# Hyena filters and turns of x ahead of the first slab, and fourteen outputs of u worked k tile by k tile

## The edit

Fourteen outputs of u, in place of ten, are worked k tile by k tile; their whole units, now twenty-one, are asked for one slab earlier each. The filters take 128 rows: the forward and backward halves of the third layer are stacked, so that one product gives their sum and another, with a sign on half of the rows, their difference, and the window is applied to those directly. The spectra and all eight turns of x stand ahead of the first slab in TensorE's order, and the window and the transform's constants are loaded ahead of the ring. Eight tiles of the slab before are held back to run behind the sum of the next. The slabs stay at four k tiles each.

```diff
 LOWS = 640


-NU = 10
+NU = 14
 FOUR = NU // 2
 WHOLE = 3 * FOUR
...
 FIRST = halves([("w_in", i) for i in range(NU)])
+SIZES = (4, 4, 4, 4)
+SLABS = [range(sum(SIZES[:i]), sum(SIZES[:i + 1])) for i in range(len(SIZES))]
+AHEAD = 8
+
+
+def front_units(i):
+
+    return KT * SIZES[i] // 4


 def ring_plan():

-    plan = halves([("ada", q, j) for q in range(4) for j in range(8)])
+    plan = [("first", i, n) for i in range(len(SLABS)) for n in range(front_units(i))]
     plan += FIRST[WHOLE:]
     w = [("w_in", o) for o in range(NU, 16)]
     w += [("w_in", 48 + o) for o in range(8)]
...
         e.dma_start(PVT[:, :], d["pv"]).then_inc(*loaded["pv"]("pv"))
         e.dma_start(zT, d["zT"]).then_inc(*loaded["z"]("zT"))
         e.dma_start(w1, d["filt_w1_2"]).then_inc(*loaded["z"]("w1"))
-        e.dma_start(w2, d["filt_w2_2"]).then_inc(*loaded["z"]("w2"))
+        e.dma_start(w2, d["filt_w2"]).then_inc(*loaded["z"]("w2"))
+        e.dma_start(w3, d["filt_w3"]).then_inc(*loaded["w3"]("w3"))
         e.dma_start(RES[:, :, :], d["x"]).then_inc(*loaded["x"]("x"))
+        e.dma_start(win, d["window"]).then_inc(*loaded["win"]("win"))
+        e.dma_start(CS, d["dft"]).then_inc(*loaded["cs"]("cs"))
         e.dma_start(IDN[:, :], d["ident"]).then_inc(*loaded["id"]("id"))
         for n, kind in enumerate(PLAN):
             if n >= RING:
                 m = n - RING
                 w.wait_ge(*(lo[UNIT_OF[m]] if m in UNIT_OF else adv[m]))
-            src = (d["ada"][kind[1], kind[2]] if kind[0] == "ada" else d[kind[0]][kind[1]])
-            e.dma_start(W[:, n % RING, :], src[:, kind[-1] * 1024:(kind[-1] + 1) * 1024]).then_inc(*landed[n % RING](n))
-            if n == 12:
-                e.dma_start(w3, d["filt_w3_2"]).then_inc(*loaded["w3"]("w3"))
-            if n == 14:
-                e.dma_start(win, d["window"]).then_inc(*loaded["win"]("win"))
-            if n == 30:
-                e.dma_start(CS, d["dft"]).then_inc(*loaded["cs"]("cs"))
+            if kind[0] == "first":
+                src = d["ada_first"][n]
+            else:
+                src = d["ada"][kind[1] - 4, kind[2]] if kind[0] == "ada" else d[kind[0]][kind[1]]
+                src = src[:, kind[-1] * 1024:(kind[-1] + 1) * 1024]
+            e.dma_start(W[:, n % RING, :], src).then_inc(*landed[n % RING](n))


     def pool(e):
         w = Waits(e)
         for u in range(WHOLE):
-            n = KT * (u // FOUR + 1) + 2 * (u % FOUR)
+            n = KT * (u // FOUR) + 2 * (u % FOUR)
             w.wait_ge(*landed[n % RING][n])
             if u >= len(WU):
                 w.wait_ge(*mm["unit", u - len(WU)])
...
+        def first_sum(i):
+
             w.wait_ge(*sv["one"])
-            w.wait_ge(*adv[ADA_END[s]])
-            if 0 < s < 4:
-                w.wait_ge(*md[s - 1])
-            for i in range(8):
-                m = mul(b[:, c + i:c + i + 1], ACC[:, s % 2, i * P:(i + 1) * P], ONE[:, 0:1], s >= 4 or (s, i) == (0, 0), True)
-            m.then_inc(*red(s))
+            w.wait_ge(*adv[FIRST_END[i]])
+            if i:
+                w.wait_ge(*md["f", i - 1])
+            for j in range(2 * SIZES[i]):
+                c = 2 * SLABS[i].start + j
+                m = mul(MODB[:, c:c + 1], ACC[:, i % 2, j * P:(j + 1) * P], ONE[:, 0:1], c == 0, True)
+            m.then_inc(*red(("f", i)))

         def columns(n, last=False):
...
                 if names:
                     m.then_inc(*mm(*names))

-        def first_tiles(u):
-
-            for t in range(8 * u, 8 * u + 8):
+        def first_tiles(begin, end):
+
+            for t in range(begin, end):
                 kt, o = divmod(t, NU)
                 b, begins, ends = bank_of(("u", o))[:, o % 2 * S:(o % 2 + 1) * S], t < NU and o % 2 == 0, kt == KT - 1
                 whi, wlo, names = columns(P)
-                if u < WHOLE:
+                if t < 8 * WHOLE:
                     w.wait_ge(*hx[kt])
                     m = mul(b, whi, xt_[kt], begins, False)
                 else:
...
             w.wait_ge(*loaded["z"]["w2"])
             if i:
                 w.wait_ge(*sl["sine", 0])
-            mul(b[0:64, 0:S], l, r, True, True).then_inc(*flp("layer", ("layer", i)))
+            mul(b[0:P if i else 64, 0:S], l, r, True, True).then_inc(*flp("layer", ("layer", i)))

         def filters():
             for n in range(4):
                 tb, ch = divmod(n, 2)
-                l = fs[:, 1, tb * P:(tb + 1) * P]
+                at = slice(tb * P, (tb + 1) * P)
                 w.wait_ge(*sl["sine", 1])
+                w.wait_ge(*sv["fz"])
                 w.wait_ge(*loaded["w3"]["w3"])
-                b, old = misc.take(("pf", n), fv, ("a", n))
+                b, old = misc.take(("ps", n), fv, ("s", n))
                 w.wait_ge(*old)
-                mul(b, l, w3[:, ch * 512:(ch + 1) * 512], True, True).then_inc(*flp(("f", n)))
-                b, old = misc.take(("pb", n), fv, ("b", n))
+                mul(b, fs[:, 1, at], w3[:, chunk(ch)], True, True).then_inc(*flp(("s", n)))
+                b, old = misc.take(("pd", n), fv, ("d", n))
                 w.wait_ge(*old)
-                mul(b, l, w3[:, 1024 + ch * 512:1024 + (ch + 1) * 512], True, True).then_inc(*flp(("b", n)))
+                w.wait_ge(*sl["minus"])
+                mul(b, fs[:, 3, at], w3[:, chunk(ch)], True, True).then_inc(*flp(("d", n)))
                 yield
             for n in range(8):
                 a, f, ch = n // 4, n // 2 % 2, n % 2
                 b, old = misc.take(("kf", n), sl, ("kf", n))
                 w.wait_ge(*old)
-                w.wait_ge(*fv["pq", 3])
+                w.wait_ge(*fv["d", 3])
                 w.wait_ge(*loaded["cs"]["cs"])
                 for tb in range(2):
                     m = mul(b, CS[:, a, tb, f * P:(f + 1) * P], pq[:, a, tb, ch * 512:(ch + 1) * 512], tb == 0, tb == 1)
...
         flt, xt = filters(), x_turns()
         layer(0, w1, zT)
-        layer(1, w2, fs[:, 1, :])
-        for n in range(START + 1):
-            if n in SLAB_ENDS:
-                ada_sum(SLAB_ENDS[n])
-            if n in X_STEPS:
-                next(xt)
-            if n in FILTER_STEPS:
-                next(flt)
-            if n in FIRST_AT:
-                first_tiles(FIRST_AT[n])
-            if n - 1 in UNIT_OF:
-                first_tiles(UNIT_OF[n - 1])
+        layer(1, w2, fs[0:64, 1, :])
+        for kind in FRONT:
+            next(xt if kind == "x" else flt)
+        w.wait_ge(*cp["x", 7])
+        w.wait_ge(*sl["kf", 7])
+        at = 0
+        for i, kts in enumerate(SLABS):
+            before = max(at, NU * kts.start - AHEAD)
+            first_tiles(at, before)
+            first_sum(i)
+            at = NU * kts.start
+            first_tiles(before, at)
+        first_tiles(at, NU * KT)
         assert next(flt, None) is None and next(xt, None) is None
         misc = Ring(MB, BANK)
-        misc.until = [(eu, ("u", NU - 1)), (md, 3), (sl, ("kf", 7)), (sl, ("kf", 7))]
+        misc.until = [(eu, ("u", 9)), (eu, ("u", 11)), (eu, ("u", 13)), (md, ("f", len(SLABS) - 1))]


         def lru():
...
                 w.wait_ge(*adv.last())
                 stt(acc, W[:, n % RING, :], SM[:, k:k + 1], acc, ALU.mult, ALU.add).then_inc(*adv(n))

+        def first_entry(n):
+
+            _, q, unit = PLAN[n]
+            c = 256 * SIZES[q]
+            acc = ACC[:, q % 2, 0:c]
+            w.wait_ge(*landed[n % RING][n])
+            w.wait_ge(*sl["c"])
+            if unit == 0 and q >= 2:
+                w.wait_ge(*red["f", q - 2])
+            for i in range(1024 // c):
+                k, src = 1024 // c * unit + i, W[:, n % RING, c * i:c * (i + 1)]
+                last = [n] if (i + 1) * c == 1024 else []
+                if k == 0:
+                    ts(acc, src, SM[:, k:k + 1], None, ALU.mult).then_inc(*adv(*last))
+                else:
+                    w.wait_ge(*adv.last())
+                    stt(acc, src, SM[:, k:k + 1], acc, ALU.mult, ALU.add).then_inc(*adv(*last))
+
         def feed(upto):
             while done["entry"] < len(PLAN):
                 n = done["entry"]
...
         filter_arg(0)
         filter_arg(1)
+        w.wait_ge(*sl["sine", 1])
+        e.memset(fs[64:P, 1, 0:1], 0.0).then_inc(*sv("fz"))

         def filters():
             for n in range(4):
                 tb, ch = divmod(n, 2)
-                c = slice(ch * 512, (ch + 1) * 512)
                 w.wait_ge(*loaded["win"]["win"])
-                w.wait_ge(*fv.last())
-                w.wait_ge(*flp["f", n])
-                tt(tmp[:, 0, :], BANK["pf", n], win[:, tb, c], ALU.mult).then_inc(*fv(("a", n)))
-                w.wait_ge(*flp["b", n])
-                tt(tmp[:, 1, :], BANK["pb", n], win[:, tb, c], ALU.mult).then_inc(*fv(("b", n)))
-                if tb == 0:
-                    w.wait_ge(*fv.last())
-                    e.memset(tmp[0:1, 1, :], 0.0).then_inc(*fv())
-                w.wait_ge(*fv.last())
```

(218 more changed lines are left out.)

## The computation

```python
c_act = jax.nn.silu(c)
mod = (c_act @ ada_w[l] + ada_b[l])[:, None, :]          # 2048 x 12288
sh1, sc1, g1, sh2, sc2, g2 = jnp.split(mod, N_MOD, axis=-1)
h = modulate(rms_norm(x, norm1_g[l]), sh1, sc1)          # h * (1 + sc1) + sh1
proj = h @ w_in[l] + b_in[l]
u, lru_gate, q, k, v, mix_gates = jnp.split(proj, SPLITS, axis=-1)
u = causal_depthwise_conv(u, conv_w[l], conv_b[l])
...
# second block: the filters of the long convolution
h = jnp.sin(fr1 * (z @ w1 + b1))
h = jnp.sin(fr2 * (h @ w2 + b2))
h = h @ w3                                               # 256 x 64 times 64 x 2048
h = h.reshape(L, 2, HYENA_WIDTH) * window[:, None, :]
h_fwd, h_bwd = h[:, 0], h[:, 1]
k2 = jnp.concatenate([h_fwd, jnp.zeros((1, HYENA_WIDTH), f32), h_bwd[1:][::-1]], axis=0)
kf = jnp.fft.rfft(k2, n=n, axis=0)
```

## Baseline

| | |
|---|---|
| time, median of 3 | 2759.12 us (2757.67 to 2760.12) |
| the profiled execution's own time | 2760.08 us |
| its span | 2758.0 us |
| TensorE busy | 2687.8 us, 97% |
| VectorE, ScalarE busy | 1896.0 us (69%), 1331.0 us (48%) |
| HBM read | 592.15 MB |
| mean granted TensorE clock | 0.997 |

### Its profile

How to read it: one execution, slowest core, us unless ns; L and a number is a source line. 1 busy time by engine, 2 the same in 40 slices (tenths; PEclk the granted TensorE clock), 3 DMA queues, 4 the chain that set the end, 5 groups by cost and what they waited for, 6 DMA issues and landing times.

```text
span 2758.0 us, 34064 instructions
## 1 busy us (share of the span) xinstructions
PE 2687.8 (97%) x13356; PEld 2257.0 (82%) x13356; DVE 1896.0 (69%) x2519; ACT 1331.0 (48%) x1885; POOL 23.3 (1%) x47
## 2 busy tenths in 40 slices
PE   4999999999999999999999999999999999999998
PEld 3788888888888788888888888887878888888886
DVE  7878677788886665554555477778577757765775
ACT  2267666544444644344434465554454434443443
POOL 0100000000000000000000000000000000000000
PEclk9999999999999999999999999999999999999999
DMA  9964667799987687555555555543545555555553
GB/s 365 373 240 161 209 199 250 254 330 363 332 279 261 204 266 232 191 191 191 191 191 191 191 183 184 178 138 131 197 164 195 192 196 187 190 191 193 187 192 130
DMA packets 161767, 598.58 MB, mean 217 GB/s; under 512 B 18215, under 2 KB 18376, under 8 KB 160264
## 3 DMA queue, kind: packets, MB, share of 16 engines
q1 hardware_dynamic: 156632, 571.51, 61.1%
q0 software_dynamic: 4976, 24.91, 2.4%
HBM read 592.15 MB, written 4.19 MB: 216 GB/s over the span
## 4 chain that ended last, share of the span: by engine, by line
PE 88%; DVE 5%; DMA 2%; ACT 2%; issue 2%; SPq 0%; POOL 0%; DVEq 0%; ACTq 0%
PE PS L670 86%; DMA W<-in_ada 2%; DVE ACC L1943 2%; DVE WL L1940 1%; ACT WH L1294 1%; DVE G L1940 1%; DVE G L1943 0%; PE PS L1075 0%; DVE TT L1940 0%; ACT L1523 0%; DVE XB L1940 0%; PE PS L886 0%; ACT TT L1550 0%; DMA W<-in_w_attn_out 0%; DVE G L1946 0%
## 5 line engine op out<-in xcount | busy, mean ns | idle before, releaser
L1940 DVE TENSOR_TENSOR WL<-W,WH 128x1024 fp32r<-128x1024 f32 x889 | 1080.7, 1223 | 671.7 <-ACT WH L1294 670.2
L1294 ACT ACTIVATE WH<-W 128x1024 fp32r<-128x1024 f32 x889 | 933.8, 1057 | 796.9 <-PE PS L670 714.6
L670 PE MATMUL PS<-XA,WH 128*128 128x512 f32 (+1 forms) x2624 | 834.3, 395 | 7.7 <-DVE WL L1940 4.8
L670 PE MATMUL PS<-WH,XA 128*128 128x512 f32 (+1 forms) x2560 | 799.9, 391 | 8.0 <-DVE XA L1940 6.2
L670 PE MATMUL PS<-WH,XB 128*128 128x512 f32 x1952 | 611.6, 391 | 0.9 <-DVE G L1940 0.7
L670 PEld LDWEIGHTS PS<-XA,WL 128*128 128x128 f32 x2584 | 485.9, 188 | 109.3 <-issue 0.7
L670 PEld LDWEIGHTS PS<-WH,XA 128*128 128x128 f32 x2560 | 480.4, 188 | 109.3 <-DVE XA L1940 7.8
L670 PE MATMUL PS<-XA,WL 128*128 128x256 f32 (+1 forms) x2584 | 515.7, 278 | 0.0
L670 PE MATMUL PS<-WL,XA 128*128 128x512 f32 (+1 forms) x1280 | 496.6, 388 | 0.0
L670 PEld LDWEIGHTS PS<-WH,XB 128*128 128x128 f32 x1952 | 366.4, 188 | 77.7 <-issue 1.2
L670 PEld LDWEIGHTS PS<-XA,WH 128*128 128x128 f32 x2624 | 407.0, 189 | 12.6 <-DVE WL L1940 6.5
(11 more groups left out here) (231 smaller groups left out, 1320.3 us busy)
## 6 DMA issues: line engine op xcount, KB each, us to landing
W<-in_ada SPq DMA_DIRECT2D x192, 512.0 KB, 6.0
W<-in_w_ffn_in SPq DMA_DIRECT2D x176, 512.0 KB, 4.2
W<-in_w_up SPq DMA_DIRECT2D x176, 512.0 KB, 4.2
W<-in_w_in SPq DMA_DIRECT2D x145, 512.0 KB, 4.2
W<-in_w_ffn_out SPq DMA_DIRECT2D x88, 512.0 KB, 3.6
W<-in_w_down SPq DMA_DIRECT2D x88, 512.0 KB, 4.4
W<-in_w_mix SPq DMA_DIRECT2D x64, 512.0 KB, 5.7
W<-in_w_lru_out SPq DMA_DIRECT2D x32, 512.0 KB, 6.0
```

Source lines behind the costliest of these rows:

```text
L670: return e.matmul(o, l, r, start=start, stop=stop, skip_group_check=True)
L1294: return e.activation(o, a, ACT.Copy)
L1940: return e.tensor_tensor(o, a, b, op)
```

## Measured

Run time went down by 0.53%.

The changed kernel takes 2744.66 us (median of 4, 2741.12 to 2748.53), the kernel before 2758.63 us (median of 4). The ratio is 0.9947, 95% interval 0.9935 to 0.9960: faster by 14 us, where 5 were forecast. The profiled execution took 2741.12 us, the fastest of the four; its span is 2739.3 us.

A forecast was written before the change was run, and what follows sets the result against it. TensorE's work plus its idle time in the front was taken as the bound. Near 145 us plus 20 us for 56 tiles gives 165 against 170 before: five us gained, one or two perhaps returned; 2754 us, 2745 to 2762.

The forecast's parts named there:

- TensorE is idle ahead of the first slab: Most of the first 48 us, 16.1 us of 20 idle; filters and remaining turns, some 20 us, were to fill it.
- 56 tiles take about 24.5 us: TensorE between slabs: whole tiles take less than the 31 us between slabs, so it waits some 5 us each twice.
- the arrival of the slabs: Modulation slabs at the front: first near 51 us, second near 82, third near 112, last near 134, near 390 GB/s.
- 33 us, as forecast: After the third slab at 112 us: sum and eight held tiles to 118, 48 tiles to 139, the rest near 145.
- the 5 us forecast: Gain behind the last slab: the same point reached at 165 us, where the kernel before reaches it near 170 us.
- The first slab was put 11 us later than before: First slab near 51 us, with seven units of w_in loaded ahead of each of the first three slabs.
- a loss of one or two us: Granted clock falls around short gaps, to 0.91 before; two such gaps may return one or two of the five us.
- The feared stall: VectorE's filter steps among first-slab entries stall the ring, every slab 10 us later, then about 2765 us; slower had chance 0.14.

## Looking back

### Why the gain was forecast at a third of what it is

The main cause of the 14 us is two parts of the change together: with fourteen outputs 48 more tiles (one k tile of one output each) are done ahead of the last modulation slab (VectorE adds up four slabs of modulation weights from the ring, one after the other; four k tiles of the input wait for each), 16.8 us of work that stood behind it, and the spectra (the filters' transforms) left that stretch for TensorE's idle time ahead of the first slab, so that the last slab's products start only 2.6 us later than before: 14.2 us gained. Neither part does it alone. With ten outputs and the filters ahead the kernel took 2754.39 us (0.9983 of before), with fourteen outputs and the spectra back between the tiles 2752.24 us (0.9974), with both 2744.66 us (0.9947). In the profiled executions the products of the mix gates, far behind the changed part, start 13.9 us sooner than before, 419.9 against 433.8 us, as much as the difference of the medians. Some 3 of the 14 us come with the rest of the change (new filter form, earlier loads, slab order): with ten outputs and the spectra between the tiles the kernel took 2756.33 us (0.9989). They are part of the same 14.2 us.

Point by point:

- That TensorE is idle ahead of the first slab and that the filters and turns fit there held: its busy time in the first 40 us went from 6.13 to 22.38 us, and the last of them ended at 49.3 us.
- That 56 tiles take about 24.5 us held: those between the second slab's sum and the third's ran from 78.35 to 102.8 us.
- The step that failed is the arrival of the slabs. They were put at 51, 82 and 112 us, so that TensorE would wait some 5 us each for the second and third slab, and the last slab's products would start near 145 us. The slabs were ready at 46, 72, 103 and 128.7 us; TensorE waited 0 and 0.28 us for the second and third, and the last slab's products started at 136.08 us. From the third slab's sum to there it was 33 us, as forecast, so the 9 us by which the third slab came sooner are the whole difference: the 5 us forecast and these 9 make the 14 measured. Some 5 of the 9 come from the first slab and 5 from the second; the third gave one back.
- It was mis-sized in two places. The first slab was put 11 us later than before, mostly for seven units of w_in (half tiles of 128 x 1024, loaded by GpSimd's queue) ahead of its end, and came 5 us later (45.5 against 40.2 us). With the same units asked for one slab later it was added up at 42.8 us, so the seven cost 2.8 us. In that kernel VectorE worked on without a wait for a transfer from 18.11 to 42.78 us, and the transfers fell to 322 GB/s from 20 to 40 us, against 404 with the units: much of their load fell into room that VectorE's pace left. What makes up the rest of the 5 us, the constants loaded earlier or VectorE's filter steps, was not told apart. The end of VectorE's timeline for that slab (start us, us, engine, line, operation, tiles, count):

```profile
29.00 13.78 DVE L1961 SCALAR_TENSOR_TENSOR ACC<-W,SM,ACC 128x1024 f32<-128x1024 f32 x10
```

- The second slab was charged with seven units as well, but there are only eight buffers for them: after the eighth unit (asked for at 46.60 us) the ninth was asked for at 60.10 us, when TensorE had used up the first, so that five units were asked for between 46 and 72 us, and the second slab came 26 us behind the first and not 31. The rate, put at 390 GB/s, was 409 here; an estimate from these figures gives 2.7 us to the two units and 1.4 us to the rate. From the second to the third slab, with eight units asked for, it was 31 us, where 30 were forecast. GpSimd's timeline shows it (start us, us, engine, line, operation, what ended the wait):

```profile
46.60 0.61 POOL L631 DMA_DIRECT2D WLf<-in_w_in  x1 [7.15 <-DMA W<-in_ada_first]
60.10 0.53 POOL L631 DMA_DIRECT2D WHf<-in_w_in  x1 [12.89 <-PE PS L680]
63.55 0.53 POOL L631 DMA_DIRECT2D WHf<-in_w_in  x1 [2.92 <-PE PS L680]
67.01 0.53 POOL L631 DMA_DIRECT2D WHf<-in_w_in  x1 [2.92 <-PE PS L680]
70.46 0.53 POOL L631 DMA_DIRECT2D WHf<-in_w_in  x1 [2.92 <-PE PS L680]
```

- Of the granted clock a loss of one or two us was expected. Behind the third slab's sum the clock was 0.91 over 20 us, and 48 matmuls took 12.29 us that take 10.61 us elsewhere: 1.7 us. The first 64 matmuls with w_in were slower too, 16.58 us for 13.98 elsewhere, but these 2.6 us cost nothing, as TensorE was still 0.28 us early for the third slab.
- The feared stall, VectorE's filter steps holding up the first slab's entries and every slab by 10 us, came only in part. The first entry started 4.8 us later than before (18.07 against 13.24 us), and VectorE was behind until 34.4 us; from 34.81 us on it waited for each entry's transfer again, so that the slab's end was set by the transfers. VectorE's timeline of the changed kernel (brackets: idle time and what ended it):

```profile
18.07 0.74 DVE L1964 TENSOR_SCALAR ACC<-W,SM 128x1024 f32<-128x1024 f32 x1
...
34.81 1.28 DVE L1961 SCALAR_TENSOR_TENSOR ACC<-W,SM,ACC 128x1024 f32<-128x1024 f32 x1 [0.43 <-DMA W<-in_ada_first]
```

- Asking for w_in one slab earlier changes nothing in the end: without it the kernel took 2743.38 us (0.9944).

What stays open: in the profiled executions the spans differ by 18.7 us, and 4.8 us of it arise after the start of the mix gates, where the code is the same. The profiled execution after is 3.5 us below the median of its four, and the one before 1.5 us above its own, together 5.0 us, so this may be the spread between executions; no run told it apart. And that the idle time ahead is worth more with fourteen outputs (7.5 us) than with ten (2 us) rests on the traces more than on the times: the start of the mix gates moved by 9.6 and by 2.0 us, while the intervals of the times barely separate the two steps.

### What to carry to other kernels

When a stretch waits for a stream that fixes its end, count what stands behind the last arrival, and move work ahead of it until the engine is just busy between arrivals; more is late, less waits. Two moves into and out of such a stretch have to be priced together: here the idle time ahead was worth 2 us with ten outputs and 7.5 us once the stretch was full. When a stream's spacing is estimated, look for what limits each of its parts, a count of buffers as well as the rate: eight buffers let the consumer itself pace the loads. And loads added to a stretch are not all paid for where another engine sets its pace: 3.7 MB cost 2.8 us of the first slab here.

### What the runs showed of the hardware

Not every wait of TensorE slows what follows. With ten outputs and filters ahead, the sixteen one-column products of a slab's sum took 3.57 us after waits of 3.64 and 3.17 us, and 1.84 us where no wait stood before them; the granted clock of the windows around the waits was below 1 (window, length, busy us and instructions of TensorE, its weight loads, VectorE, ScalarE and GpSimd, granted clock, DMA share, GB/s):

```profile
60.00:80.00 20.00, 16.36 (x66) 14.13 (x65) 15.27 (x16) 3.41 (x8) 1.69 (x3) 0.77 1.03 410
80.00:100.00 20.00, 16.83 (x77) 14.54 (x75) 14.80 (x13) 0.00 (x0) 1.58 (x3) 0.93 1.03 408
```

With the units of w_in asked for later, a wait of 3.38 us in the midst of tiles left the clock at 1.00 over the 20 us around it, and the 32 matmuls behind it took 7.17 us, where 7.07 to 7.15 us is usual. In the changed kernel a wait of 0.28 us ahead of a sum was followed by a fall to 0.91, and the sums at 76.65 and 130.80 us, with no wait, by none. But in the kernel before, a wait of 0.49 us ahead of a sum was followed by no fall (clock 1.00 from 120 to 140 us; start us, us, engine, line, operation, tiles, count, idle time before):

```profile
128.19 1.95 PE L670 MATMUL PS<-ONE,ACC 128*128 128x1 f32 x16 [0.49 <-DVE ACC L1943]
130.00 3.70 PE L670 MATMUL PS<-XAf,WLf 128*128 128x256 f32 x16
```

And a fall needs no sum: in the changed kernel, behind a wait of 6.28 us among the filters' products, eight spectrum matmuls took 6.36 us, where eight take 3.60 us at 45.70 us. So in these runs a fall stands behind most waits ahead of a sum, short or long, and behind one of 6.28 us among products, but not behind the 3.38 us between tiles; what decides it is not shown. The ratio of 3.57 to 1.84 us is 1.94, close to that of the two levels, 1.2 and 2.4 GHz. The Trainium skill, page "TensorE: Matmul & The Clock Gate", section "Part 1: The HAM clock gate", names two states of the gate, half of the pulses or all of them. The two durations agree with it.

The transfers from HBM ran at 404 to 410 GB/s for 100 us on end in the changed kernel. The Trainium skill, page "DMA: Bandwidth & Descriptors", section "Where 436 GB/s comes from", names about 358 GB/s, a core's half of its HBM stack's 716, as what binds transfers between HBM and SBUF, and 435 GB/s as the ceiling of the fabric. This core, running alone, was nearer to the second, and the measured rate decides.
